# Cached keys of a paged attention step: block transposes on VectorE and 32x32 array tiles for the query-key products

**Profiler page.** How to read it: one execution, slowest core, us unless ns; L and a number is a source line. 1 busy time by engine, 2 the same in 40 slices (tenths; PEclk the granted TensorE clock), 3 DMA queues, 4 the chain that set the end, 5 groups by cost and what they waited for, 6 DMA issues and landing times.

```text
span 2046.4 us, 39100 instructions
## 1 busy us (share of the span) xinstructions
PE 1992.4 (97%) x13957; PEld 1905.5 (93%) x13957; DVE 1236.1 (60%) x2288; ACT 878.1 (43%) x1646; POOL 167.6 (8%) x296
## 2 busy tenths in 40 slices
PE   6999999999999999999999999999999999999997
PEld 5967989899987789999999999999999999999997
DVE  5338997566669998757655545544455544455553
ACT  5335444443343333464445555433444433344443
POOL 6300000211122210010000000000000000000012
PEclk9999999999999999999999999999999999999998
DMA  9375453777879984556555555555555555555573
GB/s 242 99 129 152 125 163 97 223 233 244 241 219 315 338 252 128 153 153 197 145 154 152 146 144 154 153 144 147 158 148 143 154 153 144 147 156 149 143 209 109
DMA packets 545587, 350.63 MB, mean 171 GB/s; under 512 B 15202, under 2 KB 524410, under 8 KB 545103
## 3 DMA queue, kind: packets, MB, share of 16 engines
q1 hardware_dynamic: 518480, 263.55, 47.8%
q0 software_dynamic: 25920, 84.68, 12.9%
q10 hardware_dynamic: 1088, 1.05, 0.2%
HBM read 338.91 MB, written 10.83 MB: 171 GB/s over the span
## 4 chain that ended last, share of the span: by engine, by line
PE 69%; DMA 0%; issue 0%; ACT 0%; DVE 0%; POOL 0%; POOLq 0%; DVEq 0%; ACTq 0%
PE psG L1445 22%; PE psG L1446 21%; PE psG L1447 21%; PE psS L1442 2%; PE psM L1445 1%; PE psM L1446 1%; PE psM L1447 1%; PE psT L1439 0%; DMA vst<-in_cache_v 0%; PE psM L1439 0%; DVE OL L1314 0%; PE psM L1442 0%; PE psM L1817 0%; POOLq L426 0%; ACT WH L571 0%
## 5 line engine op out<-in xcount | busy, mean ns | idle before, releaser
L971 DVE TENSOR_TENSOR WL<-RAW,WH 128x512 fp32r<-128x512 f32 (+1 forms) x996 | 674.5, 692 | 619.2 <-ACT WH L571 617.9
L571 ACT ACTIVATE WH<-RAW 128x512 fp32r<-128x512 f32 (+1 forms) x996 | 613.8, 628 | 810.0 <-PE psG L1447 755.0
L1445 PE MATMUL psG<-XH,WH 128*128 128x320 f32 (+1 forms) x2688 | 847.6, 315 | 7.4 <-DVE WL L971 5.1
L1446 PE MATMUL psG<-XL,WH 128*128 128x320 f32 (+1 forms) x2688 | 837.7, 312 | 0.0
L1447 PE MATMUL psG<-XH,WL 128*128 128x320 f32 (+1 forms) x2688 | 835.9, 311 | 0.0
L1445 PEld LDWEIGHTS psG<-XH,WH 128*128 128x128 f32 x2688 | 507.4, 189 | 31.2 <-issue 25.8
L1446 PEld LDWEIGHTS psG<-XL,WH 128*128 128x128 f32 x2688 | 507.1, 189 | 0.9
L1447 PEld LDWEIGHTS psG<-XH,WL 128*128 128x128 f32 x2688 | 507.7, 189 | 0.0
L1445 PE MATMUL psG<-MH,WH 128*128 128x320 f32 x960 | 298.2, 311 | 0.3 <-DVE ML L1414 0.3
L1446 PE MATMUL psG<-ML,WH 128*128 128x320 f32 x960 | 297.0, 309 | 0.0
L1447 PE MATMUL psG<-MH,WL 128*128 128x320 f32 x960 | 297.0, 309 | 0.0
(11 more groups left out here) (349 smaller groups left out, 1608.1 us busy)
## 6 DMA issues: line engine op xcount, KB each, us to landing
RAW<-in_w_in SPq DMA_DIRECT2D x160, 512.0 KB, 5.2
RAW<-in_w_ffn_down SPq DMA_DIRECT2D x96, 512.0 KB, 4.6
RAW<-in_w_ffn_gate SPq DMA_DIRECT2D x88, 512.0 KB, 4.9
RAW<-in_w_ffn_up SPq DMA_DIRECT2D x88, 512.0 KB, 4.9
kst<-in_cache_k POOLq DMA_DIRECT2D x64, 512.0 KB, 4.5
vst<-in_cache_v POOLq DMA_DIRECT2D x64, 512.0 KB, 5.5
RAW<-in_w_out SPq DMA_DIRECT2D x32, 512.0 KB, 4.6
RAW<-in_w_attn_br SPq DMA_DIRECT2D x16, 512.0 KB, 5.0
```

Of the source, the lines that this page charges most:

```text
L571: act.activation(WH[:, s % 2, 4 * r:4 * r + 4, c], RAW[:, s, 4 * r:4 * r + 4, c], ACT.Copy).then_inc(hi_done, 1)
L971: dve.tensor_tensor(WL[:, s, k, c], RAW[:, s, k, c], WH[:, s % 2, k, c].bitcast(F32), ALU.subtract).then_inc(lo_done, 1)
L1445: pe.matmul(out, WH[:, s % 2, k], hi, start=start, stop=False)
L1446: pe.matmul(out, WH[:, s % 2, k], lo, start=False, stop=False)
```

**Old kernel.**

| | before |
|---|---|
| time, median of 3 | 2048.0 us |
| the profiled execution: span | 2046.4 us |
| PE busy | 1992.4 us (97%) |
| DVE busy | 1236.1 us (60%) |
| ACT busy | 878.1 us (43%) |
| POOL busy | 167.6 us (8%) |
| transposes of cached keys, PE | 512 of 128x128, from 379.8 to 584.6 us |
| products of cached keys, PE | 512 records of 256 columns, from 390.9 to 588.3 us |
| DMA while these run (379 to 590 us) | 49.54 MB, 235 GB/s; cached keys 33.05 MB |

**Reference program.**

```python
z = xn @ w_in                                  # q|k|v|iq|ik|iw|cz|ga|gb, 336 tokens x 2048 channels in
u = cz[..., :CONV_CH] * jax.nn.sigmoid(cz[..., CONV_CH:])
...
# sample_attention: 8 sequences, 8 heads of 128, pages of 128 keys
phys = take_rows(page_table, ps // PAGE_SIZE)
k_sel = jnp.where(in_past, cache_k[phys, slot].astype(k_new.dtype), take_rows(k_new, ns))
...
logits = jnp.einsum('bqhd,bqkhd->bhqk', q, k_sel).astype(jnp.float32) * (HEAD_DIM ** -0.5)
bias = jnp.moveaxis(rel_bias.astype(jnp.float32)[t5_bucket(rel)], -1, 1)
logits = jnp.where((rel >= 0)[:, None], logits + bias, MASK_VALUE)
```

**Modification.** A page comes in halves: 4 of the 8 heads' 128 columns (two pairs), 8 half pages being a chunk. VectorE turns a chunk in 4 instructions of 128x1024, each in blocks of 32x32. TensorE then multiplies tiles of 32 rows by 32 columns, 16 positions of the array, each product 128 columns wide, after the second quarter of every unit: 128 products for a chunk. The four row groups write four PSUM banks. GpSimd lays the queries out (`qpad`) and ScalarE copies the logits out, with VectorE adding the bias of the last page. The loop over the `cz` groups is unrolled on ScalarE and VectorE. Half of the convolution state is loaded later.

```diff
+KPC = 8
+KCHUNKS = 4 * PAIRS
-    ("kst", [P, 4, CC], F32, ST_V, ST_CZ), ("kTs", [P, 2, H, 2, P], F32, ST_KOUT, ST_CZ),
+    ("kstA", [P, KPC // 2, CC // 2], F32, ST_V, ST_CZ), ("kstB", [P, KPC // 2, CC // 2], F32, ST_KOUT, ST_CZ), ("kTs", [P, KPC, CC // 2], F32, ST_KOUT, ST_CZ),
+    ("qrep", [P, 4, H, NS], F32, ST_V, ST_CZ), ("qpad", [P, 2, 2, 4, 2, 2, 32], F32, ST_CZ, ST_CZ),
...
+            def half_page(n, i, kk):
+                pool.dma_start(kst[n // 4][:, n % 4:n % 4 + 1, :].rearrange("p o (x n) -> p o x n", x=2),
+                               by_head_pair[bass.ds(i, 1), :, :, kk, :].rearrange("o s x n -> s o x n")).then_inc(k_ld[n // 2], 16)
+
+            def k_chunks(g, half):
+                ids = [page(g * (2 * KPC) + (KPC * half + n), ptab2) for n in range(KPC)]
+                for kk in range(2):
+                    for n in range(KPC):
+                        if n % 2 == 0:
+                            pool.wait_ge(kt_dn, g * 16 + (8 * half + 4 * kk + n // 2 + 1))
+                        half_page(n, ids[n], kk)
...
+            def queries(g, kk):
+                for kl in range(2):
+                    k = 2 * kk + kl
+                    src = qrep[:].rearrange("p j (x k) (b q) -> p b (j x) k q", x=2, q=Q)[:, bass.ds(g * 2, 2), :, k, :]
+                    ins = pool.tensor_copy(qpad[:, kk, :, :, :, kl, Q * k:Q * k + Q].rearrange("p c j x q -> p c (j x) q"), src)
+                ins.then_inc(qp_dn, 1)
...
-            with pool.Fori(2, B * NPG // 4) as g:
-                k_pages(g)
+            with pool.Fori(1, PAIRS) as g:
+                k_chunks(g, 0)
+                pool.wait_ge(kq_done, g * 4)
+                queries(g, 0)
+                queries(g, 1)
+                k_chunks(g, 1)
...
# ScalarE
-                        act.wait_ge(k_tr, g * 16 + (4 * s + j + 5))
-                        act.activation(kTs[:, j % 2, 0:4, j // 2, :], TB[0][:].rearrange("p (h n) -> p h n", h=4), ACT.Copy).then_inc(kc_A, 1)
                         ahead_quarter(G0["cz"] + g, s, j)
+                        if s == 3 and j == 2:
+                            logits_kept(g)
...
# VectorE
+            def keys_turned(u, n):
+                dve.wait_ge(k_ld[n], 32 * (u + 1))
+                if u and n == 0:
+                    dve.wait_ge(kq_done, u)
+                dve.transpose(kTs[:, 2 * n:2 * n + 2, :].rearrange("p a n -> p (a n)"), kst[n // 2][:, 2 * n % 4:2 * n % 4 + 2, :].rearrange("p a n -> p (a n)")).then_inc(kt_dn, 1)
...
                     for j in range(4):
-                        dve.wait_ge(k_tr, g * 16 + (4 * s + j + 5))
-                        dve.tensor_copy(kTs[:, j % 2, 4:8, j // 2, :], TB[1][:].rearrange("p (h n) -> p h n", h=4)).then_inc(kc_D, 1)
-                        if j == 0:
+                        ahead_quarter(G_, s, j)
+                        if j == 0 and u:
+                            keys_turned(u, 3)
+                        if j == 1:
                             best8(m8s[:], Ws[:])
-                        if j == 2:
+                        if j and u < KCHUNKS - 1:
+                            keys_turned(u + 1, j - 1)
+                        if j == 3:
                             taken8(m8s[:], Ws[:])
-                        ahead_quarter(G_, s, j)
...
# TensorE
+            def keys_asked(u):
+                g, half, kk = u // 4, u // 2 % 2, u % 2
+                pe.wait_ge(kt_dn, 4 * u + 8)
+                if kk == 0 and half == 0:
+                    if g:
+                        pe.wait_ge(lg_ev, g)
+                    pe.wait_ge(qp_dn, 2 * g + 2)
+                if kk and half == 0:
+                    pe.wait_ge(qp_dn, 2 * g + 3)
+                for kl in range(2):
+                    for j in range(4):
+                        for i in range(4):
+                            rows = slice(32 * i, 32 * i + 32)
+                            for r in range(4):
+                                c, x = r // 2, r % 2
+                                at = 2 * P * x + P * kl + 32 * j
+                                moving = kTs[rows].rearrange("p (n c) m -> p c n m", c=2)[:, c, :, at:at + 32]
+                                ins = pe.matmul(PP[i][32 * r:32 * r + 32, P * half:P * half + P], qpad[rows, kk, c, j, x, kl, :], moving,
+                                                start=kk == kl == j == 0, stop=kk == kl == 1 and j == 3, skip_group_check=True,
+                                                tile_position=(32 * i, 32 * r))
+                ins.then_inc(kq_done, 1)
...
-                        for h in range(H):
-                            ins = tr(TB[h // 4][:, P * (h % 4):P * (h % 4) + P], kst[:, j, P * h:P * h + P])
-                        ins.then_inc(k_tr, 1)
                         x_quarter(G_, s, j)
...
+                        if j == 1:
+                            keys_asked(4 * g + s)
-                    for k in range(4):
-                        for r in range(4):
-                            h = 4 * (r % 2) + k
-                            ins = mm(SB[s // 2][32 * r:32 * r + 32, 2 * P * (s % 2):2 * P * (s % 2) + 2 * P], qsz[:, h, 2 * g + r // 2, :],
-                                     kTs[:, r // 2, h].rearrange("p t n -> p (t n)"), k == 0, k == 3)
```

More of the change, by code:

```diff
@@ L193 @@
     ("ikst", [P, PAIRS, NPG, 2, ID], F32, ST_A, ST_IKIW),
-    ("iqT", [P, H, SEQ], F32, ST_IQ, ST_INDEX), ("iqs", [P, PAIRS, 2, H, Q], F32, ST_IQ, ST_INDEX), ("iqx", [P, PAIRS, H, Q], F32, ST_IQ, ST_IKIW),
+    ("iqT", [P, H, SEQ], F32, ST_IQ, ST_INDEX), ("iqs", [P, PAIRS, 2, H, Q], F32, ST_IQ, ST_INDEX), ("iqx", [P, PAIRS, H, Q], F32, ST_IQ, ST_INDEX),
     ("ikT", [P, NT], F32, ST_IKIW, ST_INDEX), ("iwT", [P, NT], F32, ST_IKIW, ST_INDEX),
@@ L204 @@
     ("v2", [16, CC], F32, ST_V, ST_KOUT), ("Tb", [P, H, NP], F32, ST_QK, ST_PROMPT),
-    ("sct", [120, 2, CC], F32, ST_KOUT, ST_CZ),
+    ("sct", [120, 2, CC // 2], F32, ST_CZ, ST_CZ),
     ("Lp", [P, 4, NP], F32, ST_V, ST_PROMPT), ("pT", [P, 2, 3, P], F32, ST_V, ST_PROMPT),
-    ("ktok", [P, 2, 3, 2 * P], F32, ST_V, ST_KOUT), ("qsz", [P, H, B, 32], F32, ST_V, ST_CZ),
-    ("kst", [P, 4, CC], F32, ST_V, ST_CZ), ("kTs", [P, 2, H, 2, P], F32, ST_KOUT, ST_CZ),
+    ("ktok", [P, 2, 3, 2 * P], F32, ST_V, ST_KOUT), ("qsz", [P, H, B, 32], F32, ST_V, ST_KOUT),
+    ("kstA", [P, KPC // 2, CC // 2], F32, ST_V, ST_CZ), ("kstB", [P, KPC // 2, CC // 2], F32, ST_KOUT, ST_CZ), ("kTs", [P, KPC, CC // 2], F32, ST_KOUT, ST_CZ),
+    ("qrep", [P, 4, H, NS], F32, ST_V, ST_CZ), ("qpad", [P, 2, 2, 4, 2, 2, 32], F32, ST_CZ, ST_CZ),
     ("sgt", [P, NT], F32, ST_PROMPT, ST_CZ), ("cblk", [NS, NS], F32, ST_CZ, ST_SOFTMAX),
@@ L221 @@
 ]
-PLACING = ("gt iwT oT sel SGA ML kTs Ws identR rt hT relb xs QK L wrow ub sq2 vst relx OH Wp ya ikTa at sq Sp ikT IW osb "
-           "vtok xtok xTs oh vT m8p e8 Ss gsb iqx PTn sct rf cms ikst crt sqa iqs iwtok qsz rln cblk esel kst bT7 v2 Tb "
-           "qm sgt csq rp ut pairM cmp SGB iqT yp ktok Lp uss CL utok m8s ustok iktok vs CH rl prow bNw ytok pT ").split()
+PLACING = ("gt iwT oT sel SGA ML Ws identR rt hT relb xs kstB QK L wrow ub sq2 vst relx OH Wp ya ikTa kTs at sq iqx Sp ikT IW "
+           "osb vtok xtok xTs oh vT m8p e8 Ss gsb PTn rf cms ikst crt sqa qsz iqs iwtok rln cblk esel bT7 v2 Tb kstA qm sgt csq "
+           "rp ut pairM sct cmp SGB iqT yp ktok Lp uss CL utok m8s ustok iktok qpad qrep vs CH rl prow bNw ytok pT ").split()
 def layer(nc, I, O):
@@ L276, in layer @@
     QK, sq, rt, vT, vtok, v2, Tb, sct, Lp, pT, ktok, qsz = (T[x] for x in ("QK", "sq", "rt", "vT", "vtok", "v2", "Tb", "sct", "Lp", "pT", "ktok", "qsz"))
-    kst, kTs, sgt, cblk, vst, e8 = (T[x] for x in ("kst", "kTs", "sgt", "cblk", "vst", "e8"))
+    qrep, qpad, kst = T["qrep"], T["qpad"], (T["kstA"], T["kstB"])
+    kTs, sgt, cblk, vst, e8 = (T[x] for x in ("kTs", "sgt", "cblk", "vst", "e8"))
     uss = T["uss"]
@@ L324, in layer @@
         p_qk, p_lg, p_max, p_exp, p_nrm, p_tr, p_cp, p_pv, p_o = (sem(x) for x in ("p_qk", "p_lg", "p_max", "p_exp", "p_nrm", "p_tr", "p_cp", "p_pv", "p_o"))
-        ko_tr, ko_cp, ko_wr, v_wr, ln_mm, ln_dn, qs_dn, qz = sem("ko_tr"), sem("ko_cp"), sems("ko_wr", 4), sem("v_wr"), sem("ln_mm"), sem("ln_dn"), sem("qs_dn"), sem("qz")
-        side_ld, sc_tr, sc_cp, ub_z, cs_wr = sem("side_ld"), sem("sc_tr"), sem("sc_cp"), sem("ub_z"), sem("cs_wr")
-        k_ld, k_tr, kc_A, kc_D, kq_done, lg_done = sems("k_ld", 4), sem("k_tr"), sem("kc_A"), sem("kc_D"), sem("kq_done"), sem("lg_done")
+        ko_tr, ko_cp, ko_wr, v_wr, ln_mm, qs_dn, qz = sem("ko_tr"), sem("ko_cp"), sems("ko_wr", 4), sem("v_wr"), sem("ln_mm"), sem("qs_dn"), sem("qz")
+        side_ld, sc_ld, sc2_ld, sc_tr, sc_cp, ub_z, cs_wr = sem("side_ld"), sem("sc_ld"), sem("sc2_ld"), sem("sc_tr"), sem("sc_cp"), sem("ub_z"), sem("cs_wr")
+        k_ld, kt_dn, kq_done, lg_ev, lg_done = sems("k_ld", 4), sem("kt_dn"), sem("kq_done"), sem("lg_ev"), sem("lg_done")
+        qr_ld, qp_dn = sem("qr_ld"), sem("qp_dn")
```

(132 more changed lines are left out.)

**Outcome.** The edit cost 4.2% of the run time.

| | before | after |
|---|---|---|
| time, median | 2047.3 us (4 runs) | 2133.5 us (4 runs) |
| ratio | | 1.0417, 95% interval 1.0404 to 1.043 |
| the profiled execution: span | 2046.4 us | 2135.5 us |
| first to last product of cached keys | 390.9 to 588.3, 197.4 us | 387.7 to 664.7, 277.0 us |

The kernel became 4.2% slower, 86 us. Of the 89.1 us between the two profiled spans, 79.6 lie between the first and the last product of cached keys (15 periods from one chunk of products to the next: 13.06 us before, 18.1 after); behind the last one the kernel is 12.7 us longer, 5.2 of it two quarters that now follow instead of precede it, and beside the other 7.5 stand 13.7 us at half the clock (none there before) and one wait of TensorE of 3.8 instead of 1.25 us; ahead of the first it is 3.2 shorter.

What follows compares the result with a forecast made beforehand. A loop of TensorE and VectorE bounds the cz stage: 3.8 + 9.8 = 13.6 us, plus 0.7, 14.3 against 13.0. Sixteen units give +21 us, first queries a few more, less the end's gain: 2070 us, range 2034 to 2098.

Steps and rivals of the forecast that it cites:

- TensorE's own work: TensorE per unit of cz stage: 7.4 us for quarters plus about 3.8 us for chunk, 11.2 us, saving 1.8 us.
- The loop through VectorE: In each cz unit TensorE waits for VectorE's transposes: 9.8 us from chunk end to next start, period 13.6 us.
- The queries on GpSimd: In the cz stage, GpSimd's queries and ScalarE's logits, once in four units, add about 0.7 us on average.
- a chunk takes about 3.8 us: TensorE's key products in each cz unit: 128 products, 256 records at 15.6 ns, if small tiles come no faster.
- The way to the other side: Rival: sixteen tiles overlap at half the interval, chunk 1.9 us, unit 12.2 us, kernel 2036 us; chance of faster 0.30.
- DMA: In the cz stage, would not bind first: share 0.79 at this pace, though smaller pieces may raise it.

**Why the prediction was wrong.**

The prediction was 2070 us, slower, with 2034 to 2098 us as its range; measured were 2133.5 us. The direction was right, the size was nearly four times too small (23 us against 86).

**Main cause.** The key products left TensorE with less work and made it wait: between the first and the last of them it has 46.6 us of waits for transposed keys and laid-out queries and 30.1 us of pauses for instructions that were not yet fetched, and for 93 us its clock was granted at 1.2 GHz instead of 2.4. Before, it had none of the three in that stage. At the full clock and without gaps its work would be some 11.2 us a unit (48 products of 154.5 ns, 256 records of 13.0 ns, some 0.5 us at the two changes), 1.8 us less than the 13.06 before. Measured is 18.1: 11.2 of work, 3.1 of waits, 2.0 of pauses, and 1.8 that is left for the lower clock. Counted in the trace that last term comes out the same: 147 intervals between projection products were 277 ns on the average instead of 154.5, 18 us, and the chunks, less their pauses and 3.3 us each, took 11 us more; together 29 us, 1.8 a unit.

**TensorE's own work: right in the sum, in part by luck.** The prediction counted 7.4 us for the quarters and took 15.6 ns a record from the products of 64 columns, 3.8 us a chunk. The two do not fit: 256 records of 15.6 ns are 4.0 us. And the row was cut at its window's end and holds the last record's own length; from start to start the 128 records of that group are 14.0 ns apart, 3.6 us a chunk. Measured were 13.0 ns, 3.3 us, in an undisturbed burst, and 0.5 us at the two changes between large and small products that the prediction did not count: the two errors cancel in 11.2 us.

**The loop through VectorE: right in kind and size.** The prediction had 9.8 us from the end of a chunk to the start of the next, through two quarters of TensorE, ScalarE's WH and then VectorE's queue up to the fourth transpose, with TensorE waiting 2.5 us ahead of the chunk. The trace shows this chain (the gating in about every second unit), transposes of 1.24 us (1.2 forecast), and waits of 2.0 to 2.7 us in all units but the first two and the first of a group. From chunk to chunk it is 11.1 us where two of the quarters ran partly at the lower clock. With the four transposes issued as soon as the chunk is free, the waits fell from 46.6 to 9.6 us and the kernel took 2120.0 us.

**The queries on GpSimd: right.** Forecast were, with ScalarE's logits, 0.7 us on the average of a unit. The three waits are 5.4 to 5.9 us, some 3.3 more than the others, 0.6 us on the average of a unit. With the queries laid out earlier by GpSimd they are 2.5 to 3.2 us and the kernel took 2127.1 us, 6 us less.

**The step that failed: "a chunk takes about 3.8 us".** It was taken as one unbroken burst. It is 512 instructions (128 float32 products, each with two weight loads and two products in the trace), and the median chunk took 5.6 us; on the average a chunk has 3.3 us of products at the full clock and a pause of 2 us, and the rest is the lower clock. The group that the rate was read from was of 128 records, 256 instructions, and has no pause; the prediction looked at the time of a record and not at the number of instructions. Blocks of 256 came from memory never less than 3.3 us apart in any kernel of this study, and a burst uses one up in 1.7 us. Four findings carry this: all 14 pauses end 1.2 to 1.6 us after a block has landed; with half of the products left out the pauses fell from 30.1 to 1.7 us (2068.1 us in all); with a quarter of the columns and all instructions they rose to 47.2 us and the time stayed (2136.0 us, with 123 us at the lower clock instead of 93); and in the kernels that leave TensorE's order of instructions alone a given chunk pauses behind the same record (the second chunk behind the 150th, the third behind the 225th), whether VectorE's order, GpSimd's or the number of columns was changed.

**What it left out: the clock.** The prediction took every duration at the granted clock of 1.00 that the stage had before, and put what a lower clock costs at nothing without a reason. With each of the sixteen chunks the clock fell to half for 3.4 to 10.2 us, ahead of its first product, within it or right behind it, and projection products then followed each other by 280 ns instead of 154.5. That adds about 1.8 us a unit, and it lengthens the loop, whose first part are two such quarters. Each stretch follows a wait, a chunk of small products or both, and which of the two weighs more is not settled: with half of the products and 52 us of gaps 58.5 us were slow, with all of them and only 38 us of gaps, in six bursts, 104 us; with a quarter of the columns and 91 us of gaps, 123 us. None of these changes one of the two alone, and the second speaks against gaps alone.

Pauses and clock, 2.0 and 1.8 us a unit, are 57 us over the fifteen periods between the chunks. With the 7.5 us behind the last chunk, where the clock was at half for another 13.7 us and one wait grew by 2.5 us, and which was not forecast either, that is the 63.5 us between the forecast and the time, to within a us or two.

**The way to the other side** asked for records at half the interval, 1.9 us a chunk and 2036 us. The record interval did not get there, and even a kernel with half of the products, whose chunks take 1.6 us at the full clock, took 2068.1 us: 50.1 us of waits and 58.5 us at the lower clock were enough to keep it behind.

**DMA** did not bind, as forecast: its share fell from 0.79 to 0.58, and VectorE waited for a landing four times in all, 13.9 us, all of it ahead of the second chunk, where TensorE's wait is 4.4 us.

**What the experiments could not give.** No arrangement of the same work was faster than the kernel before. The costs are coupled: waits saved came back in part as pauses (37 us less of one, 17 more of the other), and fewer pauses through two bursts came with more waits. A kernel without both and with a restored clock was not made, so that the full-clock estimate of 11.2 us a unit stays an estimate. Whether blocks are late for the load on the DMA engines or for the fetching itself was not tried either.

**What to carry to other kernels.**

Cutting a product into small array tiles multiplies the instructions: count them for each burst and set them against the distance at which instruction blocks arrive (here 256 instructions in 3.3 us at the least), before trusting the interval of a short burst. A producer that is far from full can still cost a wait in every round if its last piece stands behind unrelated work in its queue; put all pieces right behind the event that frees their buffer. And a stage in which TensorE is full at the full clock has something to lose: work taken out of it was worth less here than its rows said, as gaps and small products came in its place and the clock fell with them.

**What the runs showed of the hardware.**

- Float32 products of 32 rows by 32 columns follow each other by 13.0 ns a record at 2.4 GHz with 128 moving columns, 8.5 ns with 32; at 1.2 GHz by 20.2 and 10.2 ns. The Trainium skill, page "TensorEngine Tiling (Array Packing)", section "Instruction Overhead", has about 60 cycles for each matmul; at 2.4 GHz 13.0 ns are 31 cycles and 8.5 ns are 20, so the trace does not agree for sixteen tiles that overlap, and the measurement decides.
- A 32x32 block transpose of 128x1024 float32 on VectorE takes 1.24 us, about as much per column as MAX8 over 1032 (1.223 us).
- GpSimd took 711 ns to issue a half page in two pieces a row, against 530 ns for a whole page in one.
